# The S5 state recurrence of a decoder step: a chain of complex multiply-adds on GpSimd becomes rotated real scans on VectorE

## The chip, the cores and the metric

The kernel runs on one core of a Trainium2 chip. The metric is the device time of one execution in microseconds. Before the change it is 3741.78 us, the median of three runs from 3737.51 to 3742.50.

## The reference

One layer of a hybrid decoder step, for 1024 prompt tokens and 8 samples of 8 tokens, width 1024, fp32. Two branches run in parallel on projections of the normalised input. One is an RG-LRU recurrence of 1024 channels. The other, which the change touches, is an S5 branch: 32 groups of 16 inputs with 64 complex states each.

```python
bur = einsum('nlgc,gpc->nlgp', uf, bbr); bui = einsum('nlgc,gpc->nlgp', uf, bbi)
_, _, hr, hi = associative_scan(_cplx_combine, (ar, ai, bur, bui), axis=1)   # h = a*h + b, complex
y = einsum('nlgp,gcp->nlgc', hr, c_re) - einsum('nlgp,gcp->nlgc', hi, c_im)
```

Sigmoid gates merge the branches, an output product and a residual follow, then a PEER mixer (for every token and each of 8 heads the 16 best of 16384 experts: two 1024-wide rows are fetched per expert), a gated per-layer embedding and a norm. The last S5 states are outputs too.

## The kernel before

The 1088 tokens are cut into three *parts*: tiles 0 to 2, 3 to 5, and 6, 7 and the sample tile (`SPANS`, L36). Each part has a *front* (projections, both branches, merge, output product, query product and the two top-16 selections) and then *picks*: 1088 in all, 384, 384 and 320. A pick is one indirect DMA on GpSimd's queue (L1493) that fetches 128 expert rows of 8 KB into one of 8 ring slots; VectorE multiplies and reduces it (L1420), ScalarE forms the coefficient and a scaled diagonal (L912 to L923), TensorE adds the weighted rows (L680) and frees the slot (`slot_free`).

The front of part 0 runs first, alone. The front of part c + 1 is worked in among the picks of part c: each engine's front is a Python generator whose steps are due at a pick (`mark`, `till`, `Side.upto`), so what the program text fixes is how an engine's front instructions are interleaved with its picks. Every engine executes its own list in order; semaphores join the lists. SP issues the weight loads (`weights`, L1510, five buffers deep) and the layout changes through HBM.

The S5 branch works in blocks of 8 tokens. VectorE builds the matrices once (`step_powers`, L1014, `step_outputs`, L1068, `skip_taps`, L1083). Per part: the branch input goes through HBM (`s5_input`, L1524, eight small-row transfers into `uT`), TensorE forms for every block what the block adds to the state (`s5_states`, L431, four products b = 0 to 3 in two PSUM banks), and VectorE copies these into `V` (`states`, L1172; `v_ok` counts them). For the first part `s5_states` comes after the third head of the other branch, and TensorE goes on to the next head's input products only when all four are copied (L523). GpSimd then runs the recurrence over the blocks (`front`, L1448): per block

```python
own(nc.gpsimd.tensor_tensor(cp_t[:], A8[:], V[:, b].unsqueeze(1).broadcast_to([P, 2, 2, PAIRS]), ALU.mult))
own(nc.gpsimd.tensor_tensor(cp_u[:], cp_t[:, :, 0, :], cp_t[:, :, 1, :], ALU.add))
own(nc.gpsimd.tensor_tensor(V[:, to], V[:, to], cp_u[:], ALU.add))
```

48 blocks in parts 0 and 1, 32 and the eight sample states in part 2. In part 0 these run back to back before the first gather; later one block stands before each gather issue. `own` makes each operation wait for the one before. `chain_ok` then lets TensorE form the outputs (`s5_steps`, L453: per b eight products of the input, L467, and sixteen of the states, L477). The other branch's VectorE work is `conv` (L1119) and `recurrence` (L1141), once per head of 8.

Of the kernel before, what the change touches and what calls it, by code (L numbers as in the profile page):

```python
# [163 lines left out]
def build(nc, a):  # L164
# [27 lines left out]
    rstd2 = put("rstd2", [P, NT])  # L192
    spk = put("spk", [P, KD])
    A8 = put("A8", [P, 2, 2, PAIRS])
    cp_t = put("cp_t", [P, 2, 2, PAIRS])
    cp_u = put("cp_u", [P, 2, PAIRS])
    cs_t = put("cs_t", [P, SB, 2, PAIRS])
    carry = put("carry", [P, 2, PAIRS])
    exs = put("exs", [P, 5, PAIRS])
    exi = put("exi", [P, PAIRS], I32)  # L200
    iota = put("iota", [P, TOPK])
# [43 lines left out]
    xr = region(XNT, A1)("xr", [P, MOST, D])  # L245
    xaT = region(A1, A2)("xaT", [P, 4, WIDE])
    yg = region(A1, A2)("yg", [P, NG, BLKS])
    sig = region(A1, A2)("sig", [P, 4, WIDE])
    uT = region(A2, YBT)("uT", [P, NG, BLKS])
    yaT = region(A2, YBT)("yaT", [P, 4, WIDE])  # L250
# [1 line left out]
    xt = region(YBT, MREG)("xt", [P, MOST, D])  # L252
    ybT = region(YBT, MREG)("ybT", [P, KD, WIDE])
    xn2T = region(YBT, MREG)("xn2T", [P, KD, WIDE])
    put = region(MREG, LT)
    V = put("V", [P, BLKS + 1 + SB, 2, PAIRS])
    xcB = put("xcB", [P, WIDE])
# [48 lines left out]
    def sem(name):  # L306
# [5 lines left out]
      keys_in spill_out st_out wg_in  # L312
# [3 lines left out]
      ms_ok xn_ok xnT_ok s5_arg s5_ready kd_ok v_ok conv_ok den_ok yb_ok ya_done mg_ok x2_ok ms2_ok xn2_ok top_ok  # L316
# [30 lines left out]
    def _(pe):  # L347
# [590 lines left out]
    def _(ve):  # L938
# [149 lines left out]
            v.tensor_tensor(Ksb[:, :, 0:GC], Ksb[:, :, 0:GC], dk[:], ALU.add).then_inc(g.kd_ok, 1)  # L1088


        def front(c, start):
            k = PARTS[c]
            n = k.n
# [76 lines left out]
                v.tensor_tensor(ybT[:, h, 0:n], ggs[h % 2][:, 0:n], dn[:, 0:n], ALU.mult).then_inc(g.yb_ok, 1)  # L1170

            def states():  # L1172
                for b in range(4):
                    yield mark[c, "m1", b] + 3
                    ve.wait_ge(g.used, AT[c, "m1", b] + 1)
                    src = psF[:, 4 + b % 2, 0:8 * k.nbt].rearrange("p (q r n) -> p n r q", q=4, r=2)
# [260 lines left out]
    def _(pool):  # L1437
# [7 lines left out]
        pool.wait_ge(g.ident_ok, 1)  # L1445
        nc.gpsimd.tensor_tensor(fold[:], ident[:, 0:TS], ident[:, TS:P], ALU.add).then_inc(g.fold_ok, 1)

        def front(c):  # L1448

            k = PARTS[c]  # L1450
            at = mark[c, "m1", 3] + 12
            yield at
            pool.wait_ge(g.v_ok, 4 * (c + 1))
            if c == 0:
                own(nc.gpsimd.memset(V[:, 0], 0.0))
            else:
                pool.wait_ge(g.chain_ok, c)
                own(nc.gpsimd.tensor_copy(V[:, 0], carry[:]))
            for b in range(k.nb):
                yield at + 1 + b  # L1460
                to = b + 1 if b + 1 < k.nb else k.nbt
                own(nc.gpsimd.tensor_tensor(cp_t[:], A8[:], V[:, b].unsqueeze(1).broadcast_to([P, 2, 2, PAIRS]), ALU.mult))
                own(nc.gpsimd.tensor_tensor(cp_u[:], cp_t[:, :, 0, :], cp_t[:, :, 1, :], ALU.add))
                own(nc.gpsimd.tensor_tensor(V[:, to], V[:, to], cp_u[:], ALU.add))
            if k.sample:
                yield at + 2 + k.nb
                pool.wait_ge(g.h0_in, 16)
                ini = V[:, k.nb:k.nb + SB]
                fin = V[:, k.nbt + 1:k.nbt + 1 + SB]
                for o in range(2):  # L1470
                    own(nc.gpsimd.tensor_tensor(cs_t[:], ini, A8[:, o:o + 1].broadcast_to([P, SB, 2, PAIRS]), ALU.mult))
                    for i in range(2):
                        own(nc.gpsimd.tensor_tensor(fin[:, :, o], fin[:, :, o], cs_t[:, :, i], ALU.add))
            nc.gpsimd.tensor_copy(carry[:], V[:, k.nbt]).then_inc(g.chain_ok, 1)

        for _ in front(0):
            pass
        pool.wait_ge(g.cx_out, 128)
        for p in PARTS:
            side = Side(front(p.c + 1) if p.c + 1 < NCH else iter(()))  # L1480
            for _, o, _ in p.tiles:
                for h in range(HEADS):
                    u = o * HEADS + h
                    if u == p.end * HEADS - 1:
                        side.rest()
                    pool.wait_ge(g.idx_ok, u + 1)
                    for k in range(picks_of(o)):
                        G = START[u] + k
                        side.upto(G)
# [10 lines left out]
    def _(sp):  # L1500
# [23 lines left out]
        def s5_input(c):  # L1524

            k = PARTS[c]
            sp.wait_ge(g.xa_ok, 4 * (c + 1))
            sp.dma_start(a["su"].rearrange("(f p) x -> p f x", p=P)[:, :, 0:k.n], xaT[:, :, 0:k.n]).then_inc(g.su_out, 16)
            if k.sample:
                sp.dma_start(V[:, k.nb:k.nb + SB], a["h_s5"]).then_inc(g.h0_in, 16)  # L1530
            sp.wait_ge(g.su_out, 16 * (c + 1))
            for j in range(STEP):
                sp.dma_start(uT[GC * j:GC * (j + 1), :, 0:k.nbt],  # L1533
                             a["su"].rearrange("(g c) x -> c g x", c=GC)[:, :, j * k.nbt:(j + 1) * k.nbt]).then_inc(g.ut_in, 16)
# [42 lines left out]
        for c in range(NCH):  # L1577
# [6 lines left out]
            for name, j in stream(c):  # L1584
# [64 lines left out]
}  # L1649
_SCRATCH = {  # L1650
    "su": (S5W, WIDE), "sy": (S5W, WIDE), "w_m1": (P, 4, D), "w_cx": (P, 4, D), "w_m3": (P, 4, D),
    "x3": (P * (NT - KEEP), D),
}


# [79 lines left out]
```

## Time and profile before

| | us |
|---|---|
| median of the runs | 3741.78 |
| profiled execution | 3733.82 |
| its span | 3732.0 |
| TensorE busy | 2816.3 |
| VectorE busy | 2503.0 |
| ScalarE busy | 1381.3 |
| GpSimd busy | 1455.4 |

1326.57 MB were moved, 355 GB/s over the span, 1140.92 MB of them by the gathers. The mean granted clock of TensorE was 0.876 of 2.4 GHz. In the profile, PE is TensorE, DVE VectorE, ACT ScalarE, POOL GpSimd and SP SyncE; a timeline row has the start and the length in us and then, in brackets, the idle time before and what ended it; equal neighbours are merged (x3). A matmul in fp32 is recorded as two, so counts of matmul records are twice those of the program.

### The profile page before, as it was taken

What the parts mean: (1) busy time and instruction counts of PE and PEld (TensorE: products, weight loads), DVE (VectorE), ACT (ScalarE), POOL (GpSimd) and SP (SyncE); (2) the same over time, 40 slices, a digit from 0 to 9 for tenths busy, and PEclk for the clock granted to TensorE, in tenths of its full rate; (3) what the DMA queues carried; (4) which work ended last, traced back from release to release, by engine and by line L of the source; (5) the groups of instructions that cost most, each with busy time, mean ns of one, the idle gap of its engine ahead of it and who ended that gap; (6) DMA issues with size and microseconds to landing.
All of it is one profiled execution on the core that took longest, in us unless ns stands there. A gap on an engine that the chain in (4) does not pass through costs nothing.

```text
span 3732.0 us, 36951 instructions
## 1 busy us (share of the span) xinstructions
PE 2816.3 (75%) x9988; PEld 1225.3 (33%) x9988; DVE 2503.0 (67%) x6218; ACT 1381.3 (37%) x3790; POOL 1455.4 (39%) x1493
## 2 busy tenths in 40 slices
PE   7899776876779988957678688878756666666575
PEld 5565432332334423413334344224311122122121
DVE  7710388668646668977687566579867666667784
ACT  2410123335344433233354444242223444434443
POOL 0500033447534333344275343343444344444442
PEclk9989988988789989988788799889868888898887
DMA  5543299998989999999999999999999999999995
GB/s 171 138 126 119 85 393 394 403 351 319 349 349 418 419 417 415 358 414 419 372 353 370 353 419 419 412 404 420 383 420 420 379 387 388 380 421 421 410 414 218
DMA packets 246572, 1326.57 MB, mean 355 GB/s; under 512 B 53136, under 2 KB 65936, under 8 KB 106320
## 3 DMA queue, kind: packets, MB, share of 16 engines
q0 software_dynamic: 156672, 1140.92, 75.4%
q1 hardware_dynamic: 89696, 183.30, 14.0%
q8 instruction: 83, 1.36, 0.1%
q14 instruction: 121, 0.99, 0.1%
HBM read 1305.87 MB, written 18.25 MB: 355 GB/s over the span
## 4 chain that ended last, share of the span: by engine, by line
DMA 34%; DVE 17%; issue 17%; PE 16%; ACT 5%; SPq 4%; POOL 2%; DVEq 0%; POOLq 0%; ACTq 0%
DMA ring<-in_uv,idxu 31%; PE psC L680 7%; DVE ring L1420 7%; PE psF L365 5%; SPq L1533 2%; SPq L1545 2%; PE psF L561 2%; POOL ring L1493 2%; DVE sih L1257 1%; PE psF L641 1%; DVE srep L1253 1%; DVE sih L1262 1%; ACT dg L923 1%; DMA su<-xaT 1%; ACT coef L916 1%
## 5 line engine op out<-in xcount | busy, mean ns | idle before, releaser
L1493 POOL DMA_INDIRECT ring<-in_uv,idxu x1088 | 1275.9, 1173 | 2079.2 <-PE psC L680 1344.9
L680 PE MATMUL psC<-ring,dg 128*64 128x512 f32 x4352 | 1275.7, 712 | 733.8 <-ACT dg L923 731.1
L1420 DVE CUSTOM_DVE_ANT_0 ring<-ring,xn2c 128x1024 f32<-128x1024 f32 x1088 | 1317.9, 1227 | 704.6 <-DMA ring<-in_uv,idxu 693.8
L680 PEld LDWEIGHTS psC<-ring,dg 128*64 128x64 f32 x4352 | 335.5, 154 | 1505.7 <-issue 1503.2
L912 ACT ACTIVATE act<-dot 128x2 f32<-128x2 f32 x544 | 110.6, 203 | 1586.8 <-DVE dot L1420 1585.2
L365 PE MATMUL psF<-xnT,wr 128*128 128x384 f32 (+1 forms) x1728 | 569.2, 481 | 8.8 <-DVE V L1178 7.1
L365 PEld LDWEIGHTS psF<-xnT,wr 128*128 128x128 f32 x1728 | 324.7, 193 | 283.1 <-issue 100.0
L923 ACT ACTIVATE dg<-fold,coef 128x64 f32<-128x64 f32 x1088 | 320.6, 340 | 30.6 <-PE psC L680 29.6
L916 ACT ACTIVATE coef<-act,gw 128x1 f32<-128x1 f32 x1088 | 261.1, 287 | 17.9
L365 PE MATMUL psF<-xn2T,wr 128*128 128x384 f32 (+1 forms) x768 | 256.4, 479 | 1.2 <-ACT xn2T L832 1.2
L912 ACT ACT_TABLE_LOAD x152 | 195.0, 1283 | 41.4 <-DVE dot L1420 38.9
L365 PEld LDWEIGHTS psF<-xn2T,wr 128*128 128x128 f32 x768 | 140.4, 192 | 114.5 <-issue 44.8
L641 PE MATMUL psF<-wgate,xn3T 128*128 128x512 f32 (+1 forms) x288 | 146.7, 639 | 0.0
L561 PE MATMUL psF<-wr,mgT 128*128 128x512 f32 (+1 forms) x288 | 135.2, 617 | 1.9 <-DVE mgT L1209 1.9
L365 PE MATMUL psF<-yaT,wr 128*128 128x384 f32 (+1 forms) x288 | 101.8, 501 | 36.1 <-DMA yaT<-sy 36.1
L365 PE MATMUL psF<-ybT,wr 128*128 128x384 f32 (+1 forms) x384 | 126.8, 476 | 0.0
L1204 DVE TENSOR_TENSOR sgb<-psF,sgb 128x384 f32<-128x384 f32 (+1 forms) x24 | 12.8, 533 | 119.9 <-PE psF L365 119.7
L890 ACT ACT_TABLE_LOAD x72 | 92.4, 1283 | 1.3
L365 PEld LDWEIGHTS psF<-ybT,wr 128*128 128x128 f32 x384 | 70.6, 190 | 60.7 <-issue 22.7
L1420 DVE DVE_READ_ACCUMULATOR2_ANT dot<- 128x1 f32 x1088 | 89.1, 82 | 0.0
L641 PEld LDWEIGHTS psF<-wgate,xn3T 128*128 128x128 f32 (+1 forms) x288 | 51.2, 196 | 106.4 <-issue 106.4
L365 PEld LDWEIGHTS psF<-yaT,wr 128*128 128x128 f32 x288 | 57.2, 203 | 83.8 <-DMA yaT<-sy 39.7
(250 smaller groups left out, 2428.8 us busy)
## 6 DMA issues: line engine op xcount, KB each, us to landing
wr<-in_w_wq SPq DMA_DIRECT2D x48, 512.0 KB, 7.9
ring<-in_uv,idxu POOLq DMA_INDIRECT x1088, 12.6
wr<-in_w_xb SPq DMA_DIRECT2D x24, 512.0 KB, 7.8
wr<-in_w_gb SPq DMA_DIRECT2D x24, 512.0 KB, 5.7
wr<-w_m SPq DMA_DIRECT2D x24, 512.0 KB, 5.2
wr<-in_w_ga SPq DMA_DIRECT2D x24, 512.0 KB, 7.9
wr<-in_w_gp SPq DMA_DIRECT2D x24, 512.0 KB, 7.3
wr<-in_w_yb SPq DMA_DIRECT2D x24, 512.0 KB, 7.7
```

The source lines that it names most:

```text
L365: ins = nc.tensor.matmul(psF[:, bank, 0:n], w[:, k, :], moving[:, k, 0:n], start=(k == 0), stop=(k == kn - 1))
L561: ins = nc.tensor.matmul(psF[0:rows, 3 * half + i, :], mgT[:, 2 * kk + f, P * i:P * i + rows], w[:, f, :], start=(kk + f == 0), stop=(kk + ...
L641: ins = nc.tensor.matmul(psF[0:rows, 4 + half, :], xn3T[:, f, 0:rows], wgate[:, f, 512 * half:512 * (half + 1)], start=(f == 0), stop=(f = ...
L680: ins = nc.tensor.matmul(psC[TS * half:TS * (half + 1), ab, :], dg[:, G % DIAGS, :], ring[:, G % RING, D + 512 * half:D + 512 * (half + 1) ...
L890: nc.scalar.activation(expt[0:n], top[0:n], ACT.Exp, bias=gate_sum[0:n, 0:1], accum_out=gate_sum[0:n, 1:2])
L912: nc.scalar.activation(act[:, s, 2 * q:2 * q + 2], dot[:, G % TOPK:G % TOPK + 2], ACT.Gelu_apprx_tanh).then_inc(g.act_ok, 1)
L916: nc.scalar.activation(coef[:, s, 2 * q + k:2 * q + k + 1], act[:, s, 2 * q + k:2 * q + k + 1], ACT.Copy, scale=gw[:, s, 2 * q + k:2 * q + ...
L923: nc.scalar.activation(dg[:, (G + k) % DIAGS, :], fold[:], ACT.Copy, scale=coef[:, s, 2 * q + k:2 * q + k + 1]).then_inc(g.diag_ok, 1)
L1420: ins = v.tensor_tensor_reduce(ring[:, G % RING, 0:D], ring[:, G % RING, 0:D], xn2c[:, side_of(G, o), :], 1.0, 0.0, ALU.mult, ALU.add, dot ...
L1493: pool.indirect_dma_start(out=ring[:, G % RING, :], out_offset=None, in_=a["uv"], in_offset=bass.IndirectOffsetOnAxis(ap=idxu[:, u % 2, k: ...
L1533: sp.dma_start(uT[GC * j:GC * (j + 1), :, 0:k.nbt], a["su"].rearrange("(g c) x -> c g x", c=GC)[:, :, j * k.nbt:(j + 1) * k.nbt]).then_inc ...
L1545: sp.dma_start(a["sy"].rearrange("(g c) x -> c g x", c=GC)[:, :, j * k.nbt:(j + 1) * k.nbt], yg[GC * j:GC * (j + 1), :, 0:k.nbt]).then_inc ...
```

## The change

GpSimd keeps only the gathers. With a8 = rho e^(i w) the step over one block, the states are turned by e^(-i w n) for block n, which makes the recurrence real with the constant rho; it is run as 32 scans per part (16 pairs, real and imaginary) on VectorE, and the states are turned back. The table of e^(i w n) for 48 blocks is built once on VectorE (`rotation`) from the step's cosine and sine: three squarings to the 8th power, doubling up to 48, and a renormalisation after each squaring and at the end. It lies in `tmpb`; SP writes it to HBM and loads it again as `turn` in parts 1 and 2, since `tmpb` lies where the ring is.

```diff
         def s5_steps(c):
-            yield from till(mark[c, "m1", 3] + k.nb + 8)
+            yield from till(mark[c, "m1", 3] + 14)
...
+        def rotation():
+            def unit(lo, hi):
+                re, im = tab[:, lo:hi, 0], tab[:, lo:hi, 1]
+                tt(f, re, re, ALU.mult)
+                tt(e, im, im, ALU.mult)
+                tt(f, f, e, ALU.add)
+                own(v.tensor_scalar(f, f, -0.5, 1.5, ALU.mult, ALU.add))
+                tt(re, re, f, ALU.mult)
+                tt(im, im, f, ALU.mult)
+            def times(to, n, at):
...
+            ve.wait_ge(g.m1_tr, 8)
+            own(v.tensor_copy(tab[:, 0, 0], cs))
+            own(v.tensor_copy(tab[:, 0, 1], sn))
+            unit(0, 1)
+            for _ in range(3):
+                times(1, 1, 0)
+                own(v.tensor_copy(tab[:, 0], tab[:, 1]))
+                unit(0, 1)
+            n = 1
+            while n < BLKS:
+                m = min(n, BLKS - n)
+                times(n, m, n - 1)
+                n += m
+            unit(0, BLKS)
...
             def states():
+                steps = [(1, k.nb + 1, 0)] if not k.sample else [(1, k.nb, 0), (k.nbt, k.nbt + 1, k.nb - 1)]
                 for b in range(4):
                     ve.wait_ge(g.used, AT[c, "m1", b] + 1)
-                    own(v.tensor_copy(V[:, 1:k.nb, :, 4 * b:4 * b + 4], src[:, 0:k.nb - 1]))
-                    v.tensor_copy(V[:, k.nbt:k.nbt + 1 + k.nbt - k.nb, :, 4 * b:4 * b + 4],
-                                  src[:, k.nb - 1:k.nbt]).then_inc(g.v_ok, 1)
+                    for lo, hi, at in steps:
+                        v.tensor_tensor(V[:, lo:hi, :, ps], src[:, at:at + w], ..., ALU.mult)
+                        ins = v.tensor_tensor(prod[:, at:at + w, :, ps], src[:, at:at + w], ..., ALU.mult)
+                    ins.then_inc(g.v_ok, 1)
+                yield mark[c, "m1", 3] + 5
...
+                for half in range(2):
+                    yield mark[c, "m1", 3] + 6 + half
+                    for p in range(PAIRS):
+                        ins = v.tensor_tensor_scan(V[:, 1:1 + w, half, p], rho[:, p:p + 1].broadcast_to([P, w]),
+                                                   V[:, 1:1 + w, half, p], 0.0, ALU.mult, ALU.add)
...
+                v.tensor_copy(carry[:], V[:, k.nbt]).then_inc(g.chain_ok, 1)
...
                 if c == 0 and h == 1:
                     skip_taps()
+                    rotation()
                 yield from recurrence(h)
...
-        def front(c):
...
+        pool.wait_ge(g.rot_out, 16)
...
             sp.wait_ge(g.su_out, 16 * (c + 1))
+            if c > 0:
+                sp.wait_ge(g.rot_out, 16)
+                sp.dma_start(turn[:, 0:k.nb].rearrange("p b r g -> p (b r g)"),
+                             a["rot"][:, 0:k.nb * 2 * PAIRS]).then_inc(g.rot_in, 16)
             for j in range(STEP):
                 sp.dma_start(uT[GC * j:GC * (j + 1), :, 0:k.nbt],
...
+                if c == 0 and (name, j) == ("m3", 1):
+                    sp.wait_ge(g.rot_ok, 1)
+                    sp.dma_start(a["rot"], tmpb[:, 0:BLKS * 2 * PAIRS]).then_inc(g.rot_out, 16)
```

VectorE in the front of part 0, with the change, from the last of `skip_taps` (`Ksb`) to the first convolution after the states; in between rows 153 to 234 are the table, of which the first and the last few stand here (`tmpb` is the table, `M1T` scratch).

```order
152 L1090 TENSOR_TENSOR Ksb<-Ksb,dk 16x32x16
153 L1123 COPY tmpb<-s5s 128x16
...
231 L959 TENSOR_TENSOR tmpb<-tmpb,M1T 128x48x16 x2
234 L1139 COPY rho<-s5s 128x16
235 L1200 TENSOR_SCALAR dn<-rt 128x384
...
251 L1240 TENSOR_TENSOR V<-psF,tmpb 128x96x4
252 L1242 TENSOR_TENSOR prod<-psF,tmpb 128x96x4
253 L1251 TENSOR_TENSOR V<-V,prod 128x48x16
257 L1260 SCALAR_TENSOR_TENSOR V<-rho,V 128x48 x32
258 L1269 TENSOR_TENSOR prod<-V,tmpb 128x1536
262 L1289 COPY carry<-V 128x32
263 L1174 COPY xpad<-nconv 128x3
```

Before, row 153 was already the recurrence's first operation (now row 235), and the convolution followed the last copy of the states.

TensorE in part 1, before, around the state outputs (L467, L477) among the picks (L680; four are two picks); `xcA` is the last but one head's gate product.

```order
198 L365 MATMUL psF<-xnT,wr 128x384 x6
199 L680 MATMUL psC<-ring,dg 64x512 x4
200 L396 MATMUL psF<-xcA,wri 128x384 x2
201 L680 MATMUL psC<-ring,dg 64x512 x32
202 L467 MATMUL psF<-uT,wr 128x48 x8
203 L477 MATMUL psF<-V,wr 128x48 x16
```

And with the change:

```order
198 L367 MATMUL psF<-xnT,wr 128x384 x6
199 L682 MATMUL psC<-ring,dg 64x512 x4
200 L398 MATMUL psF<-xcA,wri 128x384 x2
201 L469 MATMUL psF<-uT,wr 128x48 x8
202 L682 MATMUL psC<-ring,dg 64x512 x4
203 L479 MATMUL psF<-V,wr 128x48 x16
```

The sixteen picks between the gate product and the state outputs are gone from that place. The last selection scores of the part's front stand behind pick 336 instead of 348. In part 2 the order of TensorE's work is the same as before.

## Rows read from the trace of the kernel before

**Rows 1.** The chain that ended last, in order of time: start us, us, what.
```profile
180.43 287.36 issue
```

**Rows 2.** Windows: stretch, length, busy us of each engine, granted clock, DMA share, GB/s.
```profile
200.00:300.00 100.00, 100.00 (x345) 62.43 (x345) 15.17 (x22) 13.40 (x23) 0.00 (x0) 0.94 0.39 118
...
783.00:918.00 135.00, 116.06 (x378) 50.73 (x376) 114.74 (x218) 70.64 (x160) 94.88 (x136) 0.94 0.91 340
918.00:974.00 56.00, 24.84 (x66) 6.72 (x67) 38.62 (x78) 23.38 (x58) 41.14 (x62) 0.64 0.84 294
1150.00:1300.00 150.00, 142.41 (x480) 63.72 (x478) 90.40 (x194) 70.01 (x170) 61.87 (x52) 1.00 1.02 418
1853.00:1995.00 142.00, 113.11 (x383) 53.52 (x384) 119.16 (x264) 68.85 (x167) 97.85 (x145) 0.89 0.93 349
```

**Rows 3.** GpSimd's timeline, part 0's front and part 1's.
```profile
118.52 0.25 POOL L1463 TENSOR_TENSOR cp_u<-cp_t 128x32 f32<-128x32 f32 x1
...
860.87 1.03 POOL L1493 DMA_INDIRECT ring<-in_uv,idxu  x1 [0.83 <-PE psC L680]
...
863.75 1.11 POOL L1464 TENSOR_TENSOR V<-V,cp_u 128x32 f32<-128x32 f32 x1
865.70 0.98 POOL L1493 DMA_INDIRECT ring<-in_uv,idxu  x1 [0.83 <-PE psC L680]
```

**Rows 4.** VectorE's groups in 783-918, 918-974, 1853-1995 us: busy, mean ns, idle before.
```profile
L1420 DVE CUSTOM_DVE_ANT_0 ring<-ring,xn2c 128x1024 f32<-128x1024 f32 x38 | 46.8, 1252 | 16.3 <-DMA ring<-in_uv,idxu 15.7 <-ACT act L912 0.3
...
L1420 DVE CUSTOM_DVE_ANT_0 ring<-ring,xn2c 128x1024 f32<-128x1024 f32 x16 | 19.9, 1258 | 16.1 <-DMA ring<-in_uv,idxu 15.9
...
L1420 DVE CUSTOM_DVE_ANT_0 ring<-ring,xn2c 128x1024 f32<-128x1024 f32 x41 | 50.3, 1255 | 12.9 <-DMA ring<-in_uv,idxu 12.3 <-ACT act L912 0.4
```

**Rows 5.** VectorE's timeline while it builds the matrices.
```profile
32.76 0.59 DVE L957 TENSOR_TENSOR s5s<-s5s 128x16 f32<-128x16 f32 x3
33.39 0.25 DVE L1039 RECIPROCAL s5s<-s5s 128x16 f32<-128x16 f32 x1
...
36.28 0.42 DVE L957 TENSOR_TENSOR bb<-bb,tmpb 128x256 f32<-128x256 f32 x1
36.73 0.42 DVE L957 TENSOR_TENSOR bb<-s5w,s5s 128x256 f32<-128x256 f32 x1
```

**Rows 6.** VectorE's timeline around the second recurrence, and at 234 us.
```profile
105.63 0.36 DVE L1148 TENSOR_SCALAR dn<-rt 128x384 f32<-128x384 f32 x1 [2.11 <-ACT rt L760]
...
110.86 0.96 DVE L1165 TENSOR_TENSOR_SCAN dn<-av,ig 128x384 f32<-128x384 f32 x1
...
113.09 0.17 DVE L1178 COPY V<-psF 128x8 f32<-128x8 f32 x1
113.17 0.54 DVE L1177 COPY V<-psF 128x376 f32<-128x376 f32 x1
...
233.91 1.76 DVE L1196 TENSOR_TENSOR yaT<-yaT,sig 128x1536 f32<-128x1536 f32 x1 [12.81 <-ACT sig L809]
```

**Rows 7.** TensorE's timeline in the front of part 0.
```profile
113.40 3.66 PE L445 MATMUL psF<-uT,wr 128*64 128x48 f32 x64 [6.38 <-DVE V L1178]
...
180.49 3.65 PE L467 MATMUL psF<-uT,wr 128*128 128x48 f32 x16 [4.26 <-POOL carry L1474]
```

**Rows 8.** Windows in the front of part 0, columns as in rows 2.
```profile
55.00:59.00 4.00, 3.80 (x37) 3.46 (x36) 3.38 (x19) 2.79 (x6) 0.00 (x0) 0.61 0.46 184
181.00:209.00 28.00, 28.00 (x191) 27.36 (x190) 6.51 (x9) 4.41 (x9) 0.00 (x0) 0.50 0.37 114
```

**Rows 9.** TensorE's timeline among the picks of part 0.
```profile
763.89 3.66 PE L445 MATMUL psF<-uT,wr 128*64 128x48 f32 x64 [20.20 <-DMA wr<-w_m]
...
973.59 3.65 PE L467 MATMUL psF<-uT,wr 128*128 128x48 f32 x16 [1.81 <-POOL carry L1474]
...
991.73 1.99 PE L467 MATMUL psF<-uT,wr 128*128 128x48 f32 x16
```

**Rows 10.** DMA issues of the page: what, queue, count, KB each, median us to landing.
```profile
wr<-in_w_xb SPq DMA_DIRECT2D x24, 512.0 KB, 7.8
```

More of the change, by code:

```diff
@@ L1088, in skip_taps @@
             v.tensor_tensor(Ksb[:, :, 0:GC], Ksb[:, :, 0:GC], dk[:], ALU.add).then_inc(g.kd_ok, 1)
+        def rotation():
+            tab = tmpb[:, 0:BLKS * 2 * PAIRS].rearrange("p (b r g) -> p b r g", b=BLKS, r=2)
+            tmp = M1T[:].rearrange("p g r j c -> p (g r j c)")
+            big, small = tmp[:, 0:BLKS * PAIRS].rearrange("p (b g) -> p b g", b=BLKS), tmp[:, BLKS * PAIRS:2 * BLKS * PAIRS]
+            small = small.rearrange("p (b g) -> p b g", b=BLKS)
+            def unit(lo, hi):
+                re, im = tab[:, lo:hi, 0], tab[:, lo:hi, 1]
+                f, e = big[:, 0:hi - lo], small[:, 0:hi - lo]
+                tt(f, re, re, ALU.mult)
[5 more added lines that the diff above has]
+            def times(to, n, at):
+                wr_, wi_ = (tab[:, at:at + 1, i].broadcast_to([P, n, PAIRS]) for i in range(2))
+                f, e = big[:, 0:n], small[:, 0:n]
+                tt(f, tab[:, 0:n, 0], wr_, ALU.mult)
+                tt(e, tab[:, 0:n, 1], wi_, ALU.mult)
+                tt(f, f, e, ALU.subtract)
+                tt(e, tab[:, 0:n, 0], wi_, ALU.mult)
+                tt(tab[:, to:to + n, 1], tab[:, 0:n, 1], wr_, ALU.mult)
+                tt(tab[:, to:to + n, 1], tab[:, to:to + n, 1], e, ALU.add)
+                own(v.tensor_copy(tab[:, to:to + n, 0], f))
+            ve.wait_ge(g.m1_tr, 8)
[12 more added lines that the diff above has]
+            unit(0, BLKS)
+            own(v.tensor_scalar(t1, mag, 1.0, None, ALU.mult))
+            for _ in range(3):
+                tt(t1, t1, t1, ALU.mult)
+            v.tensor_copy(rho[:], t1).then_inc(g.rot_ok, 1)
+            ve.wait_ge(g.rot_ok, 1)
         def front(c, start):
@@ L1172, in states @@
             def states():
+                tab = tmpb[:, 0:BLKS * 2 * PAIRS].rearrange("p (b r g) -> p b r g", b=BLKS, r=2) if c == 0 else turn
+                if c > 0:
+                    own(v.tensor_copy(V[:, 0], carry[:]))
+                else:
+                    own(v.memset(V[:, 0], 0.0))
+                steps = [(1, k.nb + 1, 0)] if not k.sample else [(1, k.nb, 0), (k.nbt, k.nbt + 1, k.nb - 1)]
                 for b in range(4):
@@ new lines, in states @@
+                    for lo, hi, at in steps:
+                        w = hi - lo
+                        v.tensor_tensor(V[:, lo:hi, :, ps], src[:, at:at + w],
+                                        tab[:, at:at + w, 0:1, ps].broadcast_to([P, w, 2, 4]), ALU.mult)
+                        ins = v.tensor_tensor(prod[:, at:at + w, :, ps], src[:, at:at + w],
+                                              tab[:, at:at + w, 1:2, ps].broadcast_to([P, w, 2, 4]), ALU.mult)
+                    if k.sample:
+                        ins = v.tensor_copy(V[:, k.nbt + 1:k.nbt + 1 + SB, :, ps], src[:, k.nb:k.nbt])
@@ new lines, in states @@
+                    ins.then_inc(g.v_ok, 1)
+                yield mark[c, "m1", 3] + 5
+                ve.wait_ge(g.v_ok, 4 * (c + 1))
+                for lo, hi, at in steps:
+                    w = hi - lo
+                    v.tensor_tensor(V[:, lo:hi, 0], V[:, lo:hi, 0], prod[:, at:at + w, 1], ALU.add)
+                    ins = v.tensor_tensor(V[:, lo:hi, 1], V[:, lo:hi, 1], prod[:, at:at + w, 0], ALU.subtract)
+                own(ins)
+                own(v.tensor_tensor(cp_u[:], V[:, 0], rho[:].unsqueeze(1).broadcast_to([P, 2, PAIRS]), ALU.mult))
@@ new lines, in states @@
+                own(v.tensor_tensor(V[:, 1], V[:, 1], cp_u[:], ALU.add))
+                w = steps[0][1] - 1
+                for half in range(2):
[3 more added lines that the diff above has]
+                                                   V[:, 1:1 + w, half, p], 0.0, ALU.mult, ALU.add)
+                own(ins)
+                if k.sample:
+                    own(v.tensor_tensor(cp_u[:], V[:, k.nb - 1], rho[:].unsqueeze(1).broadcast_to([P, 2, PAIRS]), ALU.mult))
+                    own(v.tensor_tensor(V[:, k.nbt], V[:, k.nbt], cp_u[:], ALU.add))
@@ new lines, in states @@
+                yield mark[c, "m1", 3] + 8
+                for lo, hi, at in steps:
+                    w = hi - lo
+                    ins = v.tensor_tensor(prod[:, at:at + w], V[:, lo:hi], tab[:, at:at + w, 1:2].broadcast_to([P, w, 2, PAIRS]), ALU.mult)
+                own(ins)
+                yield mark[c, "m1", 3] + 9
+                for lo, hi, at in steps:
+                    w = hi - lo
+                    ins = v.tensor_tensor(V[:, lo:hi], V[:, lo:hi], tab[:, at:at + w, 0:1].broadcast_to([P, w, 2, PAIRS]), ALU.mult)
@@ new lines, in states @@
+                own(ins)
+                for lo, hi, at in steps:
+                    w = hi - lo
+                    v.tensor_tensor(V[:, lo:hi, 0], V[:, lo:hi, 0], prod[:, at:at + w, 1], ALU.subtract)
+                    ins = v.tensor_tensor(V[:, lo:hi, 1], V[:, lo:hi, 1], prod[:, at:at + w, 0], ALU.add)
+                own(ins)
+                if k.sample:
+                    ve.wait_ge(g.h0_in, 16)
+                    ini = V[:, k.nb:k.nb + SB]
+                    fin = V[:, k.nbt + 1:k.nbt + 1 + SB]
+                    for o in range(2):
+                        own(v.tensor_tensor(cs_t[:], ini, A8[:, o:o + 1].broadcast_to([P, SB, 2, PAIRS]), ALU.mult))
+                        for i in range(2):
+                            own(v.tensor_tensor(fin[:, :, o], fin[:, :, o], cs_t[:, :, i], ALU.add))
@@ L1446, in _ @@
         nc.gpsimd.tensor_tensor(fold[:], ident[:, 0:TS], ident[:, TS:P], ALU.add).then_inc(g.fold_ok, 1)
-        def front(c):
[L1450 to L1477, printed above, removed]
         pool.wait_ge(g.cx_out, 128)
+        pool.wait_ge(g.rot_out, 16)
         for p in PARTS:
-            side = Side(front(p.c + 1) if p.c + 1 < NCH else iter(()))
             for _, o, _ in p.tiles:
@@ L1483, in _ @@
                     u = o * HEADS + h
-                    if u == p.end * HEADS - 1:
-                        side.rest()
                     pool.wait_ge(g.idx_ok, u + 1)
```

16 lines of the change are left out of this document (11 added, 5 removed).

## The prediction, made before the changed kernel ran

> **What bounds the kernel now.** The program has two stages, and I read the chain of waits first to see which engine sets each. Until the first gather it has one unbroken piece of 287 us from 180 us on, called issue [rows 1], in which it met no wait; the stretches name the engine: from 200 to 300 us TensorE was busy for 100 of 100 us [rows 2]. So TensorE bounds the front of part 0, and whatever delays it there arrives at the end in full. After that the chain alternates between gather transfers and whatever holds the gathers up. So I next asked for the stretches of the gather stage. Where nothing disturbs them the transfers move 418 GB/s (1150 to 1300 us, [rows 2]). The reader is to see three stretches that fall short in the same rows: 340 GB/s from 783 to 918 us and 294 from 918 to 974 (the front of part 1 while GpSimd runs the chain), and 349 from 1853 to 1995 (the same for part 2). At 418 GB/s those bytes would have taken 25, 17 and 23 us less (135 x (1 - 340/418), and so on): 65 us is the most that the gather stage can give back here.
>
> What holds the gathers up there is the next question. GpSimd's timeline shows the chain's three operations between any two gather issues: from one issue to the next 4.8 us in the piece shown, against about 2.5 us for a pick's 1.05 MB at 418 GB/s [rows 3]. VectorE's groups show that it waited for gathers for only 15.7 us of the first stretch, 15.9 us of the second and 12.3 us of the third [rows 4], and it was busy for 114.7 of 135 us, 38.6 of 56 and 119.2 of 142 [rows 2]. So in the first and third stretch VectorE is nearly a bound itself; in the second, where its front work has run out, GpSimd alone sets the pace.
>
> **The change, part by part.** All sums are against the profiled execution, 3733.8 us with a span of 3732.0; the median of the runs shown is 3741.8, and I carry the difference over to it.
>
> *The front of part 0.* The table is built before the second recurrence: 62 operations of 16 columns, 7 each of 32, 64 and 128, 14 of 256, and 6 of 768, each waiting for the one before. Three such of 16 columns take 0.63 us from the first start to the next operation's, so 0.21 each, and one of 256 takes 0.45 [rows 5]. The line through these two gives 0.23, 0.26, 0.32 and 0.97 for the sizes without a row: 13.0 + 5.7 + 6.3 + 5.8 = 31 us. VectorE waited 2.1 us at that place [rows 6], so 29 us are new. TensorE has by then issued the first two state products and waits for VectorE to read them; that wait was 6.4 us [rows 7]; nothing else is queued that it may do, since its program has the input products of the next head behind that wait. Each of the four reads is now two operations of about 0.55 us instead of 0.54 and 0.17 [rows 6], which adds about 1 us there. The input products behind them begin about 30 us later.
>
> The rest of the state work stays off TensorE's path. It is 14.5 us: four additions of 768 columns 3.8, two products of 1536 3.6 (1.76 each, [rows 6]), 32 scans, and four small operations 0.7. A scan of 384 columns takes 0.96 [rows 6], so one of 48 takes an eighth of it, 0.12, and at most the 0.21 of a 16-column operation on top; independent operations start up to 0.09 before their predecessor ends (the copies, [rows 6]). That is 4 to 10 us for 32, and I take 0.2 each, 6.4, near the 16-column row. VectorE then does the next convolution (3 us) some 5 us before TensorE asks for it, because TensorE has 22 us of input products to do first. That cover gone, its length would be added.
>
> In return TensorE no longer waits 4.3 us for GpSimd before the output products of the state [rows 7]. Those ran for 28 us at a granted clock of 0.50, 1.2 GHz, although TensorE was busy all the time [rows 8]. Whether they would keep the full clock if TensorE reached them without a pause no row shows: during the small transposes at 55 to 59 us it was 0.61 on average although TensorE was busy for 3.8 of 4 us [rows 8]. A group of 16 of them took 1.99 us at the higher clock in part 1 and 3.65 here [rows 7, 9], and there are eight groups of about that length, so the bounds are 0 and 8 x 1.66 = 13 us; I take 2, because the transposes are the nearest row. Sum: +30 - 4 - 2 = **+24 us** (12 to 31, the upper end with 0.25 a small operation and slow first matmuls after the longer pause).
>
> *The first stretch of part 1.* VectorE gets 14.5 us of rotation and scans and 4 x 0.43 more in the reads, 16.2 us. It had 15.7 us of gather waits there, which exist because the issues came late, and these now come early. 114.7 + 16.2 is 131 us, and the 4 to 5 us of small gaps that are neither remain: 135 us as before. **0 us** (-4, if only gaps shrink, to +16, if every new operation meets a full queue).
>
> One rule speaks against any gain from the whole move. In this trace GpSimd's steps do stretch beside VectorE: 0.25 us with VectorE idle, 1.11 us in the gather stage [rows 3], so the two engines do get into each other's way. The Trainium skill, Perfetto Trace Analysis, Optimizing Scalar/DVE Operations, says that these two share an SBUF read port, so that moving operations between them might not help; by that rule all three stretches stay as they are, which is the first rival below, and the trace agrees at least that the engines stretch each other.
>
> *The second stretch.* TensorE's output products no longer wait for 56 picks after the state products but for 14: in the order listing they follow the last gate products directly, 16 picks earlier, and the scores end 12 picks earlier. Those 12 picks then run at the end of part 0 with no front beside them, at 2.5 us: 30 us. The other 4 fall among the output products at about 3.5: 14 us. Before, the 16 took 56. That is -12; the output products also ran partly at half clock there after the sparse picks (1.7 us more in each of three groups, as the first of them shows against a later one, [rows 9]), -5; and VectorE's remaining 8 us of front work must go somewhere, half of it beside the products: +4. **-13 us** (-20 to 0).
>
> *Part 2.* The order of TensorE's work is the same; only who supplies the states changes. The blocks are 31 plus 1, each operation is issued twice, and the eight sample states move over too: about 14.7 us after the reads and 2.4 in them. 119.2 + 17 + 5 of gaps is 141 of 142 us; the waits of 12.3 cannot all vanish. **+4 us** (-3 to +17).
>
> *The table's way through HBM.* The store in part 0 has nobody waiting. The loads stand ahead of the eight transfers of the turned input on the SP queue, 786 KB in part 1 and 524 KB in part 2, and TensorE stood still 20.2 us in part 1, and about as long in part 2, for a weight that comes behind those eight [rows 9]; each load delays that. At 418 GB/s they take 1.9 and 1.3 us; by the 7.8 us to landing of a 512 KB weight [rows 10], 12 and 8. I take half the engines' rate beside gathers, 4 and 2.5. **+6 us** (3 to 20).
>
> Sum: 24 + 0 - 13 + 4 + 6 = +21: 3755 against the profiled execution, **3763 us** against the median.
>
> **The rivals.** *Moving does not help* (0.20): VectorE is as much the bound of the stretches as GpSimd was, and the freed picks give nothing either. For it: 85% busy in the first and third [rows 2]; against it: the second stretch has VectorE idle 16 us. 24 + 6 = +30: 3772 us. The Trainium skill's rule above, Perfetto Trace Analysis, would have it end here.
>
> *The gathers run free* (0.14, the other side): GpSimd was the only brake; the new VectorE work falls where VectorE waited for gathers (44 us in the three stretches, [rows 4], against 50 us of new work), and the transfers return to 418 GB/s. -65 + 30 = -35: 3707 us. For it: the pitch of issues; against it: the little that VectorE waits. It decides when the three stretches together give back over 38 us.
>
> *They half do* (0.14): 24 + 6 - 30 gives no change.
>
> *A clump* (0.10): the new work of parts 1 and 2 sits within some eight picks each, behind which eight ring slots run dry, so it is added in full: 24 + 16 + 17 + 6 - 13 = +50: 3792 us.
>
> **How the numbers follow.** My forecast has 0.42. A change within 0.2%, 7.5 us, is no change. Faster: the free gathers, 0.14. Same: the half case and the edge of the forecast, 0.15. Slower: the rest, 0.71. The range, 3735 to 3790, takes in the half case, the bounds of the front and most of the clump, and leaves out the free gathers.
>
> **What would show it.** Right: the first gather at about 492 us instead of 468; a wait of TensorE of about 35 us for VectorE before the input products; no wait for GpSimd; the first and third stretch within 5 us of 135 and 142 at a higher busy share of VectorE; the output products of part 1 right behind the gates; stalls of 24 us before the state products. Wrong: a table built in under 20 us, a front that ends before 480 us, or stretches at 400 GB/s.

## The result and the profile after

The changed kernel takes 3711.74 us in the median (four runs, 3704.28 to 3713.89), 0.9919 of the time before with a 95% interval of 0.9906 to 0.9931: 30 us faster, where 21 us slower was forecast. The time lies outside the range given. The profiled execution took 3704.28 us with a span of 3702.5, 29.5 us less than the one of before.

The front came out late, as forecast. In TensorE's timeline (start, length, what, then in brackets the idle time before and what ended it) the wait for VectorE ahead of the second half of the state products grew from 6.4 us [rows 7] to 33.4, the wait for GpSimd is gone, and the first state outputs run at the higher clock:

```profile
77.49 21.37 PE L427 MATMUL psF<-CX,bb 64*16 64x128 f32 x128 [5.85 <-DVE s5s L1082]
...
149.52 3.66 PE L447 MATMUL psF<-uT,wr 128*64 128x48 f32 x64 [33.40 <-DVE prod L1242]
...
212.45 1.88 PE L469 MATMUL psF<-uT,wr 128*128 128x48 f32 x16
214.26 2.05 PE L479 MATMUL psF<-V,wr 64*128 64x48 f32 x32
...
224.01 3.65 PE L469 MATMUL psF<-uT,wr 128*128 128x48 f32 x16 [1.98 <-ACT yg L774]
```

VectorE's timeline of the same execution holds the table's first and last operations and, behind the reads, the state work:

```profile
111.06 0.15 DVE L1123 COPY tmpb<-s5s 128x16 f32<-128x16 f32 x1
...
138.28 1.95 DVE L959 TENSOR_TENSOR tmpb<-tmpb,M1T 128x768 f32<-128x768 f32 x2
...
141.11 0.17 DVE L1139 COPY rho<-s5s 128x16 f32<-128x16 f32 x1
...
156.59 5.05 DVE L1260 TENSOR_TENSOR_SCAN V<-rho,V 128x48 f32<-128x48 f32 x32
...
167.12 0.18 DVE L1289 COPY carry<-V 128x32 f32<-128x32 f32 x1
```

The table took 30.2 us (111.06 to 141.28), the state work 13.0 (154.28 to 167.30), its 32 scans 0.16 us each. GpSimd's timeline has the first gather at 497 us instead of 468:

```profile
497.12 1.09 POOL L1572 DMA_INDIRECT ring<-in_uv,idxu  x1 [494.26 <-issue]
```

So the gather stage gave back 58 us where 3 were forecast. Some of that stands where the change does nothing. The windows of the changed kernel (columns as in rows 2) show the stretch from 1150 to 1300 us, in which neither GpSimd's steps nor VectorE's new work lie, at 425 GB/s, where it was 418 [rows 2]; behind it the two that answer to the slow stretches of part 1, picks 112 to 144 and 144 to 160:

```profile
1150.00:1300.00 150.00, 134.69 (x438) 57.71 (x438) 91.74 (x197) 62.67 (x164) 58.06 (x48) 0.95 1.01 425
...
837.00:954.00 117.00, 98.41 (x327) 44.20 (x324) 110.22 (x213) 64.60 (x140) 36.35 (x33) 0.93 0.92 359
954.00:998.00 44.00, 42.81 (x274) 24.22 (x272) 35.40 (x72) 24.49 (x65) 17.95 (x16) 0.95 0.97 397
```

Two things had to be told apart: what the change's own parts do, and what makes the gathers faster where it has none.

### The profile page after: what moved, and what is told of

Same layout as the page of the kernel before. It is cut to its first block, busy times and chain, and to the rows that moved or that the text cites. A ratio compares the mean times of both kernels' runs of the same rounds, so it can differ in the third digit from the quotient of the medians.

```text
span 3702.5 us, 36818 instructions
## 1 busy us (share of the span) xinstructions
PE 2802.2 (76%) x9988; PEld 1216.8 (33%) x9988; DVE 2558.9 (69%) x6473; ACT 1378.7 (37%) x3788; POOL 1280.1 (35%) x1097
## 4 chain that ended last, share of the span: by engine, by line
DMA 32%; DVE 26%; PE 22%; issue 9%; ACT 5%; SPq 4%; POOL 1%; DVEq 0%; POOLq 0%; ACTq 0%
DMA ring<-in_uv,idxu 30%; PE psF L367 10%; DVE ring L1532 9%; PE psC L682 6%; PE psF L563 3%; SPq L1616 2%; SPq L1628 2%; DVE sih L1369 1%; DVE srep L1365 1%; DVE sih L1374 1%; POOL ring L1572 1%; DVE dn L1201 1%; PE psF L643 1%; DMA su<-xaT 1%; DMA o_y<-xn 1%
## 5 line engine op out<-in xcount | busy, mean ns | idle before, releaser
L447 PE MATMUL psF<-uT,wr 128*64 128x48 f32 (+1 forms) x384 | 18.9, 272 | 93.9 <-DMA wr<-w_m 48.4
```

## The experiments on the rate of the gathers

**The kernel before, once more, beside three variants of the change.**

> The kernel before once more, on the same chip as the next three. In undisturbed stretches of the gather stage the profile of before shows 414 to 421 GB/s and that of the changed kernel 419 to 427. If the change itself makes the gathers faster everywhere, 1150 to 1300 us shows 418 GB/s again here and the next three, which have the change, show 425; if it is the execution or the chip, all four show the same rate, and about 15 to 20 us of the difference of the two profiled executions are not the change's.

Measured: 3739.54 us, and 419 GB/s in that stretch; the three variants below, one of which has GpSimd's steps back, show 425. So the rate goes with the program and not with the execution, and GpSimd's steps are not its cause. This run also showed something of the front: its first gather came at 478.1 us, not 468. The products at L425 took 21.37 us at a granted clock of 0.50, as in the changed kernel above, where the profile shown of before had them at 0.85:

```profile
77.19 14.07 PE L425 MATMUL psF<-CX,bb 64*16 64x128 f32 x128 [4.60 <-DVE s5s L1080]
```

Of the seven kernels run here that have the front of before, six reach the first gather between 476.8 and 478.7 us and one at 469.5. Against 478 the change delays it by 19 to 21 us and not by 29.

**Two things that the change brings along besides its work**: an array in HBM, and another layout of SBUF. It drops `cp_t` (256 bytes per partition) and adds `rho` (64), so all that lies behind moves by 192 bytes; the ring, which the gathers write, goes from byte 78016, which is 192 beyond a multiple of 256, to 77824, a multiple. Each was given to the kernel before by itself. First the array:

```diff
+    "rot": (P, 2 * PAIRS * BLKS),
...
+                    sp.dma_start(a["rot"], tmpb[:, 0:BLKS * 2 * PAIRS]).then_inc(g.rot_out, 16)
```

> The kernel before with only the change's array in HBM: 786 KB more of scratch, written once in the front of part 0 and never read. If the place of the arrays in HBM makes the gathers faster, 425 GB/s between 1150 and 1300 us and 3713 to 3728 us; if it is the place in SBUF, 418 GB/s and 3738 to 3740.

Measured: 3739.84 us, 0.9992 of before (0.9978 to 1.0005), 419 GB/s. The array does nothing. Then the place:

```diff
     carry = put("carry", [P, 2, PAIRS])
+    pad = put("pad", [P, PAIRS])
```

> The kernel before with one tile of 64 bytes per partition put where the change has its rho: everything behind it in SBUF, the ring among it, moves by 64 bytes, nothing else changes. In the changed kernel and its three variants the ring lies at the same place modulo 256 bytes, which is not that of before. If that place makes the gathers faster, 1150 to 1300 us shows 425 GB/s instead of 418, and the time is 10 to 25 us less, 3713 to 3728. If it is the extra array in HBM, 418 GB/s and 3738.

Measured: 3715.85 us, 0.9918 of before (0.9900 to 0.9936), and the same stretch of its windows reads

```profile
1150.00:1300.00 150.00, 147.66 (x501) 65.99 (x498) 92.94 (x198) 71.92 (x176) 61.95 (x53) 1.00 1.01 425
```

Sixty-four unused bytes gain as much as the whole change. The counterpart is the changed kernel with its ring put back, on one chip with the changed kernel itself:

```diff
+    pad = put("pad", [P, 3 * PAIRS])
     exs = put("exs", [P, 5, PAIRS])
```

> The changed kernel with 192 bytes of padding per partition, which put the ring at the address that it had before (78016, 192 beyond a multiple of 256); nothing else differs. Theory A (the time that the change won is that of the ring's new place alone, and its own parts cancel): 418 GB/s from 1150 to 1300 us and 0.997 to 1.003 of before, 3731 to 3753 us. Theory G (the gain is GpSimd's and stays): 3705 to 3720 us.

> The changed kernel once more, on one chip with the next three. 3704 to 3714 us, about 0.992 of before; the first gather at 497 us.

Measured: at the old place 3739.13 us, 0.9998 of before (0.9989 to 1.0007) and 419 GB/s; the changed kernel 3705.62, 0.9912 (0.9897 to 0.9926), 425 GB/s. Theory A holds: the change's own parts cancel to within 4 us.

Which places are good, and whose place it is, three more runs of the kernel before tell. 192 bytes of padding instead of 64:

> The kernel before with the ring moved by 192 bytes, to 128 beyond a multiple of 256. With 64 bytes, to a multiple of 256, the gathers went from 418 to 425 GB/s. If they need a multiple of 256, this place is as bad as the old one or nearly: 418 to 421 GB/s, 3730 to 3742 us. If a multiple of 128 is enough: 425 GB/s, 3713 to 3722 us.

Measured: 1.0002 of before (0.9991 to 1.0012), 3740.24 us, 419 GB/s. A multiple of 128 is not enough. Then 64 bytes directly ahead of the ring, and directly behind it:

```diff
+    put.at[0] += 64
     RINGS = put.at[0]
```

```diff
-    FRONT = put.at[0]
+    FRONT = put.at[0] + 64
```

> The kernel before with the 64 bytes of padding directly ahead of the ring: the ring and everything behind it move to multiples of 256, the tiles ahead of it stay. If it is the ring (or what is behind it), 425 GB/s from 1150 to 1300 us and 0.99 of before, as with the padding ahead of all tiles; if it is a tile ahead of the ring, 418 GB/s and 1.00.

> The kernel before with the 64 bytes directly behind the ring: the ring stays at 192 beyond a multiple of 256, the weight buffers and the front's tiles move. If the ring's place decides, 418 to 419 GB/s and 1.00 of before; if that of the weight buffers does, 425 GB/s and 0.99.

Measured: ahead of the ring 3705.03 us, 0.9896 (0.9880 to 0.9913), 425 GB/s; behind it 3733.82, 0.9981 (0.9969 to 0.9993), with windows of

```profile
1150.00:1300.00 150.00, 144.26 (x488) 64.18 (x487) 91.36 (x195) 72.14 (x173) 58.80 (x51) 1.00 1.02 421
```

It is the ring: the gain comes only when it moves. It was not moved without the tiles behind it, though. These, the weight buffers among them, give 0.2% when they move alone, which was not forecast; which of them does was not tried.

## The experiments on GpSimd's hold

**GpSimd's steps back as ghosts.** Ahead of each gather issue where a step stood for parts 1 and 2, GpSimd does the same three operations on tiles of its own:

```diff
...
+                own(nc.gpsimd.tensor_tensor(gh_t[:], A8[:], gh_v[:].unsqueeze(1).broadcast_to([P, 2, 2, PAIRS]), ALU.mult))
+                own(nc.gpsimd.tensor_tensor(gh_u[:], gh_t[:, :, 0, :], gh_t[:, :, 1, :], ALU.add))
+                own(nc.gpsimd.tensor_tensor(gh_v[:], gh_v[:], gh_u[:], ALU.add))
```

> The changed kernel with the old GpSimd steps put back beside the gathers of parts 1 and 2, on tiles that nobody else reads, so that only their time on GpSimd returns. Theory G (GpSimd's steps held the gathers up, and VectorE's new work fits into the waits that this left): most of what the gather stage gave back is lost again, 30 to 50 us, so 3742 to 3762 us. Theory V (my prediction's: VectorE bounds the stretches by then, so GpSimd's pace no longer matters much): under 12 us, below 3724. Theory P (the gain came from TensorE's outputs no longer waiting for the chain): under 5 us.

Measured: 3735.65 us, 0.9997 of before (0.9987 to 1.0008); by the ratios that is 0.0078 of 3740, or 29 us, more than the changed kernel, and 37 between the two profiled executions. That is some 6 us below the range of theory G, and far above what the other two allow. GpSimd's timeline shows the hold as in rows 3, a gather issued only when the step ahead of it is done (L1569):

```profile
911.85 0.98 POOL L1588 DMA_INDIRECT ring<-in_uv,idxu  x1 [0.83 <-POOL gh_v L1569]
912.85 0.68 POOL L1567 TENSOR_TENSOR gh_t<-A,gh_v 128x64 f32<-128x64 f32 x1
913.61 0.25 POOL L1568 TENSOR_TENSOR gh_u<-gh_t 128x32 f32<-128x32 f32 x1
913.94 0.25 POOL L1569 TENSOR_TENSOR gh_v<-gh_v,gh_u 128x32 f32<-128x32 f32 x1
915.02 0.97 POOL L1588 DMA_INDIRECT ring<-in_uv,idxu  x1 [0.83 <-POOL gh_v L1569]
```

**The steps left out of before**, with the ring at its good place.

```diff
             for b in range(k.nb):
                 yield at + 1 + b
+                if c > 0:
+                    continue
```

> The kernel before with the 64 bytes that move the ring to a multiple of 256, and with GpSimd's steps of parts 1 and 2 left out (the recurrence over the blocks is not computed there; TensorE's outputs still come behind pick 152). It prices GpSimd's hold on the gathers without any new work on VectorE. By the ghost steps, which cost 37 us between two profiled executions, 25 to 37 us below the 3716 of the padded kernel: 3679 to 3691. By my prediction's view, in which VectorE was nearly the bound in two of three stretches, at most the second stretch gains, 10 to 17 us: 3699 to 3706.

Measured: 3678.65 us, 0.9826 of before (0.9803 to 0.9848): 34 us below the padded kernel by the ratios. The hold is 29 to 37 us by either way of asking, and theory V's 12 us fall. The reason is in the windows of picks 112 to 144 and in VectorE's groups of picks 112 to 160 (mean ns of one, then idle before). The padded kernel:

```profile
816.00:941.00 125.00, 92.72 (x299) 39.23 (x297) 107.18 (x201) 66.83 (x142) 89.99 (x129) 0.89 0.88 322
```

```profile
L1421 DVE CUSTOM_DVE_ANT_0 ring<-ring,xn2c 128x1024 f32<-128x1024 f32 x48 | 59.8, 1264 | 30.9 <-DMA ring<-in_uv,idxu 30.6
```

The same without GpSimd's steps:

```profile
815.00:921.00 106.00, 93.32 (x310) 40.42 (x308) 98.91 (x190) 60.63 (x135) 35.58 (x32) 0.95 0.95 380
```

```profile
L1421 DVE CUSTOM_DVE_ANT_0 ring<-ring,xn2c 128x1024 f32<-128x1024 f32 x50 | 59.7, 1227 | 11.0 <-DMA ring<-in_uv,idxu 10.5
```

And the changed kernel's group, whose window stands above:

```profile
L1532 DVE CUSTOM_DVE_ANT_0 ring<-ring,xn2c 128x1024 f32<-128x1024 f32 x50 | 59.3, 1223 | 7.7 <-DMA ring<-in_uv,idxu 7.3
```

In picks 112 to 144 VectorE was busy for 107 of 125 us. Without GpSimd's steps the stretch shrank to 106 us, and with the change to 117, with VectorE busy for 93 to 94% both times. So the steps set the pace there, and once they are gone VectorE does: in the changed kernel its products on the ring waited only 0.3 us in all in these picks, and the 7 us of the group above lie in the sixteen behind. Theory V is right that VectorE bounds these picks in the changed kernel, and wrong that GpSimd's pace no longer matters by then: with the ghosts they took 124 us. Between the padded kernel and the changed one VectorE's busy time in these picks rose by 3.0 us only.

**TensorE's outputs back behind pick 152.**

```diff
-            yield from till(mark[c, "m1", 3] + 14)
+            yield from till(mark[c, "m1", 3] + k.nb + 8)
```

> The changed kernel with TensorE's state outputs of part 1 back behind pick 152 instead of 136; nothing waits there any more. Theory P and the term of my prediction for the second stretch: 13 us are lost, 3725 us, with part 0's picks ending 13 us later. Theory G: the gathers keep their rate whatever TensorE does there, so within 5 us of the changed kernel, 3707 to 3717.

Measured: 3713.84 us, 0.9930 of before (0.9913 to 0.9947), which is 4 us more than the changed kernel by the ratios, with intervals that overlap; 7 to 10 us more in the gather stage than in the changed kernel's two profiled executions. The time lies in theory G's range; the gather stage lies between the two forecasts, and four executions do not settle the size. The profiled execution shows where the picks moved: 144 to 160 took 5 us more than in the changed kernel and 336 to 384 nine, but 112 to 144, which is now free of the outputs, took 109.9 us, seven less.

The table puts the stage together. It gives the time from one gather's issue to another's, by GpSimd's timeline of one profiled execution each (the whole stage varies by some us between two of the same kernel: 3146.2 and 3149.4 for the two of the changed one).

| picks | before, array in HBM | change, ring at old place | before, padded | changed kernel (second) | padded, no steps | ghosts |
|---|---|---|---|---|---|---|
| 0 to 96 | 272.3 | 272.4 | 269.2 | 269.0 | 272.1 | 269.7 |
| 96 to 112 | 69.1 | 71.7 | 68.4 | 71.6 | 66.3 | 78.2 |
| 112 to 144 | 123.4 | 116.5 | 124.9 | 117.0 | 106.0 | 124.2 |
| 144 to 160 | 51.8 | 44.5 | 49.9 | 45.0 | 48.2 | 47.3 |
| 160 to 336 | 540.4 | 544.0 | 538.2 | 534.6 | 534.8 | 540.2 |
| 336 to 384 | 138.4 | 128.0 | 137.5 | 127.7 | 137.1 | 128.9 |
| 384 to 768 | 1160.8 | 1161.9 | 1149.1 | 1141.4 | 1139.1 | 1156.8 |
| 768 to 1087 | 847.4 | 847.3 | 842.2 | 840.1 | 842.5 | 842.2 |
| all | 3203.5 | 3186.4 | 3179.5 | 3146.2 | 3146.2 | 3187.4 |

The changed kernel needs as long for its gathers as the one that has no steps at all. What it loses against that one in picks 96 to 160 (233.6 us against 220.5), where VectorE's new work and the first of the table's loads lie, it gets back for the most part in picks 336 to 384, where the earlier outputs leave it less to do. Against the padded kernel, leaving the steps out saves 23 us in picks 96 to 160, and the change keeps 10 of them.

## The experiments on the front

**Part 0 as before, the table elsewhere.** VectorE only copies in part 0, GpSimd runs the 48 steps there, and the table is built behind the last head's recurrence.

```diff
...
+            if c == 0:
+                rotation()
             yield mark[c, "glu", 3] + 4
```

> Part 0 as before (chain on GpSimd, copies on VectorE), parts 1 and 2 as changed; the table is built on VectorE after the last head of part 0, where TensorE forms the state outputs. If the changed kernel's front is later by the table alone, the first gather comes at 468 to 476 us again instead of 497, the gather stage is that of the changed kernel, and the time is 22 to 29 us less: 3683 to 3690. If the table still delays the front from its new place, up to 3712.

Measured: 3706.17 us, 0.9916 (0.9902 to 0.9929); the first gather at 494.8. The miss was one of place. VectorE's timeline shows that the last recurrence itself waits, until TensorE has done the state outputs, and TensorE's that it then stood still for the table:

```profile
223.96 0.36 DVE L1201 TENSOR_SCALAR dn<-rt 128x384 f32<-128x384 f32 x1 [26.39 <-ACT rt L763]
```

```profile
262.93 4.70 PE L368 MATMUL psF<-yaT,wr 128*128 128x384 f32 x8 [14.88 <-DVE yaT L1319]
```

**The table in that wait of 26 us**, ahead of the last recurrence.

```diff
+                if c == 0 and h == KD - 1:
+                    rotation()
                 yield from recurrence(h)
```

> Part 0 on GpSimd as before and the table on VectorE, now ahead of the last head's recurrence, where the run before this one showed VectorE idle for 26.4 us; there it stood behind that recurrence and TensorE lost 14.9 us. The table of 30 us ends about 4 us after the gate of the last head would have released VectorE. Expected: the first gather at 478 to 484 us instead of 495 to 499, the gather stage as in the changed kernel, 3690 to 3697 us. If the front's end does not hang on the table, 3706 again.

Measured: 3693.20 us, 0.9848 of before (0.9827 to 0.9869), the first gather at 477.4. **The table ahead of the first recurrence**, everything else as changed:

```diff
+                if c == 0 and h == 0:
+                    rotation()
                 if c == 0 and h == 1:
                     skip_taps()
-                    rotation()
```

> The changed kernel with the table built ahead of the first recurrence instead of the second, where the changed kernel's VectorE waits 19.9 us for ScalarE. If TensorE's 33 us wait is the table on the path, it shrinks to 13 to 21 us, the first gather comes at 477 to 485 us and the time falls by 12 to 20 us, to 3692 to 3700. If the front has another limit there, no change.

Measured: 3691.67 us, 0.9864 (0.9845 to 0.9883), the first gather at 478.4; TensorE's wait is down to

```profile
131.18 3.46 PE L447 MATMUL psF<-uT,wr 128*64 128x48 f32 x64 [5.23 <-DVE prod L1242]
```

after 8.97 us ahead of the first half. Both versions beat both kernels, and both lie below the padded kernel before, whose interval on the same chip was 0.9900 to 0.9936. Here the move is worth 20 and 26 us by the ratios, the gather stage of the change without its front (12 and 18 against the kernel with the padding directly ahead of the ring, which ran on another chip).

## Why the prediction was wrong

**The step that failed is the sum itself, "24 + 0 − 13 + 4 + 6 = +21": it has no term for where the ring lies.** The lines of the diff that drop `cp_t` and add `rho` were read as costing nothing. They put the ring on a multiple of 256 bytes, and that alone gave 0.9918 in the padded kernel, 31 us, where the whole change gave 0.9919. The change with the ring where it was took 0.9998 (0.9989 to 1.0007): no change, where +21 was forecast. So two errors stand side by side, 31 us of a term left out and some 20 of terms mis-sized. The step behind the second is the one that held VectorE for nearly the bound of the first and third stretch, so that freeing GpSimd would give nothing there; without GpSimd's steps picks 112 to 144 took 106 us instead of 125.

*The front*, forecast +24 (12 to 31): 19 to 21 us against the fronts that had the same clock ahead of it. The table was 30.2 us instead of 31, the wait for GpSimd gone as forecast, and the state outputs took 26.0 us (212.45 to 238.41) against 28.8 in the padded kernel, the 2 us taken for the clock being 2.8. VectorE's wait at that place, which the table fills, was 4.0 us in the padded kernel's execution and not 2.1; that is the other part of what the forecast was too high by. Of the 29 us between the two profiles shown, about ten were the start of the front in the profile of before, 7.3 of them the clock of the products at L425.

*The first stretch*, forecast 0 (−4 to +16): −7 in picks 112 to 144 at the old place, −12 in all of 96 to 160; in picks 103 to 139, which the prediction's window from 783 to 918 us held, it is −17 (133 to 116 us). The step is "114.7 + 16.2 is 131 us, and the 4 to 5 us of small gaps … remain": it took for fixed what VectorE did in a stretch that GpSimd slowed. In picks 103 to 139 VectorE was busy for 112.9 us in the padded kernel, for 96.5 without the steps, with 21 operations fewer in these picks, and for 109.5 with the change. So the new work came on top of 97 us and not of 115. In VectorE's timeline of the changed kernel it stands between these two rows, ahead of the issue of pick 112 at 837.40 us:

```profile
805.30 0.17 DVE L1227 COPY V<-carry 128x32 f32<-128x32 f32 x1
...
837.08 0.18 DVE L1289 COPY carry<-V 128x32 f32<-128x32 f32 x1
```

VectorE's operations also got shorter without GpSimd beside them, the products on the ring from 1264 to 1223 ns, which is 2 us for 48. The rule on the port that VectorE and GpSimd share (the Trainium skill, Perfetto Trace Analysis, Optimizing Scalar/DVE Operations), which the prediction cited for the first rival, is borne out in the stretching (1264, 1223 and, with ghosts, 1251 ns) and not in the conclusion that the three stretches stay as they are, since the work shrank in moving: GpSimd's three operations took 29.4, 22.2 and 21.2 us in part 1 by its groups, 72.8 together, where VectorE needs about 13 for a part, and they no longer stand ahead of the gather issues.

*The second stretch*, forecast −13 (−20 to 0): −14. In the old place's column 144 to 160 gives −7, 336 to 384 (the twelve picks freed at the end of the part) −10, and 160 to 336 takes 4 back. By the run with the outputs put back, moving them costs 7 us in picks 112 to 144, so that what is owed to them is nearer to −7 to −10; the prediction did not count that cost. The outputs stand right behind the gate products, as TensorE's timeline of the changed kernel has it:

```profile
943.60 1.56 PE L398 MATMUL psF<-xcA,wri 128*128 128x384 f32 x4
947.94 3.24 PE L469 MATMUL psF<-uT,wr 128*128 128x48 f32 x16 [2.79 <-issue]
```

*Part 2's stretch*, forecast +4 (−3 to +17): picks 448 to 496 took 157.7 instead of 166.6 us, −9, in these two executions. The six others with the steps of before took 160.1 to 164.3, and those with the change 156.2 to 159.2, so −6 is nearer. Without the steps it was 153.8; that VectorE's own work moved there as in part 1 was not looked at. *The loads of the table*, forecast +6 (3 to 20): TensorE's waits for the weight behind the turned input grew by 4.5 and 2.4 us, as forecast (4 and 2.5), from 20.2 [rows 9] and 21.3 us to

```profile
795.36 3.35 PE L447 MATMUL psF<-uT,wr 128*64 128x48 f32 x64 [24.70 <-DMA wr<-w_m]
...
1822.27 1.94 PE L447 MATMUL psF<-uT,wr 128*64 128x40 f32 x32 [23.73 <-DMA wr<-w_m]
```

What that cost in picks is not shown: 96 to 112 took 2 to 3 us more, but VectorE's new work lies there too, and 384 to 448 differ by up to 10 us between executions with the same work. Taken by whole parts at the old place, which does not depend on where a stretch is cut, part 1's picks (0 to 384) took 18 us less where the prediction's terms add up to −9 (0, −13 and 4 for the loads), part 2's (384 to 768) 1 us more where they add up to +6.5, and the front some 20 instead of 24. That is +3 for the sum, against −1 by the medians, where +21 was forecast.

*The rivals.* The free gathers (−35, 3707 us) came nearest to the time, by luck. They were right that GpSimd was the brake, but the rate did not return to 418 GB/s in the stretches by that: it is 359 and 397, with VectorE at 94% in the first. By the rival's own test, over 38 us from the three stretches, it fails: at the old place they gave 20 to 23. What made up the rest was the ring. Without it the half case, no change, is what the change is. The "50 us of new work" held against the free gathers counted part 0 too; by the prediction's own terms, parts 1 and 2 get 16.2 and 17.

## What to carry to other kernels

A diff that adds or drops a small tile moves every buffer allocated behind it: before pricing a change, compare the address of the buffer that the bulk of the transfers writes, and after it, compare the rate in a stretch that the change does not touch. If that moved, pad one side until both agree, and only then ask what the change does. An engine's busy time in a stretch that another engine slows does not say how long the stretch takes without that other engine: here VectorE was busy for 86% of 125 us, and with GpSimd's steps left out the same picks took 106. A run that leaves the suspected brake out answers this before the change is built.

## What was not expected of the hardware

- The gathers of 8 KB rows ran at 425 GB/s into a ring at a multiple of 256 bytes, and at 418 to 421 at 192 or 128 bytes beyond one (1150 to 1300 us): 0.8% of the kernel's time (1.0% with the padding directly ahead of the ring). The two variants of the change with the first gather at 477 and 478 us show 423 and 422 there, where a dip to 406 and 401 from 1280 to 1300 us lies in the window; from 1160 to 1280 us they show 425. The Trainium skill, DMA: Bandwidth & Descriptors, How a descriptor splits into AXI transactions, says that a descriptor that does not start on a multiple of 256 bytes begins at the boundary below, and that the bytes ahead of its start cost beats of 32 bytes. An estimate from that page: 192 bytes are 6 beats beside the 256 of a row, 2.3%, and 128 bytes 4 beats, 1.6%. The rates differ by 1.0 to 1.7%; that 128 bytes cost less than 192 no run shows. The page speaks of reads, the ring is written.
- TensorE ran the same 128 products at L425 in 14.07 us in one execution, in 17.72 in another and in 21.37 or 21.38 in the fourteen others, at granted clocks of 0.85, 0.67 and 0.50 or 0.51 from 77 to 98 us, after the same instructions. What decides between these no run shows.
- A scan of 48 columns took 0.16 us where 32 follow each other, an eighth of one of 384 [rows 6] and 0.04 on top.
